# Order of the weights' and the hidden tiles' parts, and the bank waits, in the feed-forwards of a two-model kernel

### Which function is being tuned?

```python
def swiglu(h, w_gate, w_up, w_down):             # first model, F = 2816
    return (jax.nn.silu(h @ w_gate) * (h @ w_up)) @ w_down
x = x + 0.5 * mx[2] * swiglu(modulate(rms_norm(x), mx[0], mx[1]), *ffn1)
...
def swiglu_2(h, w_gate, w_up, w_down):           # second model, F = 2752
    return (jax.nn.silu(h @ w_gate) * (h @ w_up)) @ w_down
x = x + 0.5 * swiglu_2(rmsnorm(x, ffn1_norm[l]), ffn1_w_gate[l], ffn1_w_up[l], ffn1_w_down[l])
...
x = x + 0.5 * swiglu_2(rmsnorm(x, ffn2_norm[l]), ffn2_w_gate[l], ffn2_w_up[l], ffn2_w_down[l])
```

### Which lines change?

In the deferred feed-forwards the hidden parts of an up chunk (`hid_hi` on ScalarE, `hid_lo` on VectorE) are no longer made at the end of that chunk's turn, but in the next chunk's turn, behind the weights' parts that are made there. In the other feed-forwards their place stays. In all feed-forwards TensorE no longer waits for all eight banks ahead of the down stage, but for each at the first product that goes to it.

```diff
 # pe_ffn, run
                             for p in "AAAAVVVV":
-                                j = pe.take(p)
-                                pe.wait_ge(freed[p][j % 4], pe.opens(j, p))
-                                jobs.append((p, j))
+                                jobs.append((p, pe.take(p)))
...
                             done = last and q == len(tiles) - 1
+                            if hidden_at + q == 0:
+                                pe.wait_ge(freed[p][j % 4], pe.opens(j, p))
                             ins = products(banks[p][j % 4][:, 0:n], w, (r, q, slice(t * P, t * P + P)),
 # act_ffn
+            def hidden_hi(w, q, at):
+                act.wait_ge(v_a, act.next(v_a))
+                act.eng.activation(hid_hi[0:w, at, 0:n], hid32[0:w, q, 0:n], ACT.Copy).then_inc(a_v, 1)
...
                         act_hi(act, 1 + (b[i + 1] if i < len(chunks) - 1 else b[0]), 1)
                     act.job["chunk"] += 1
                     act.job["split"] += 1
+                    for q, (_, w) in enumerate(behind):
+                        hidden_hi(w, q, at)
+                        at += 1
+                    behind = tiles if gain and kind == "up" else []
...
-                    if kind == "up":
+                    if kind == "up" and not gain:
                         for q, (_, w) in enumerate(tiles):
-                            act.wait_ge(v_a, act.next(v_a))
-                            act.eng.activation(hid_hi[0:w, at, 0:n], hid32[0:w, q, 0:n], ACT.Copy).then_inc(a_v, 1)
+                            hidden_hi(w, q, at)
                             at += 1
 # vec_ffn
+            def hidden_lo(tiles, at):
+                for q, (_, w) in enumerate(tiles):
+                    v.wait_ge(a_v, v.next(a_v))
+                    v.eng.tensor_tensor(hid_lo[0:w, at + q, 0:n], hid32[0:w, q, 0:n], hid_hi[0:w, at + q, 0:n].bitcast(F32),
+                                        ALU.subtract).then_inc(v_self, 1)
+                    v.wait_ge(v_self, v.next(v_self))
+                v.eng.sem_inc(v_pe, 1)
...
                         vec_lo(v, 1 + (b[i + 1] if i < len(chunks) - 1 else b[0]), 1)
                     v.job["chunk"] += 1
                     v.job["split"] += 1
+                    if behind:
+                        hidden_lo(behind, at)
+                        at += len(behind)
+                    behind = tiles if gain and kind == "up" else []
...
-                    for q, (_, w) in enumerate(tiles):
-                        v.wait_ge(a_v, v.next(a_v))
-                        v.eng.tensor_tensor(hid_lo[0:w, at, 0:n], hid32[0:w, q, 0:n], hid_hi[0:w, at, 0:n].bitcast(F32),
-                                            ALU.subtract).then_inc(v_self, 1)
-                        v.wait_ge(v_self, v.next(v_self))
-                        at += 1
-                    v.eng.sem_inc(v_pe, 1)
+                    if not gain:
+                        hidden_lo(tiles, at)
+                        at += len(tiles)
```

More of the change, by code:

```diff
@@ L651, in run @@
                 rows, turned = 0, 0
+                behind = []
                 for i, (kind, tiles) in enumerate(chunks):
```

### What did one profiled run look like?

The page is one execution under the profiler, slowest core; times in us unless marked ns, Lnnn a source line. Parts: engine busy times, 40 slices in busy tenths (PEclk is TensorE's granted clock), DMA queues, the critical chain, the costliest instruction groups (busy, mean ns, idle before and its releaser), DMA issues.

```text
span 3535.4 us, 50192 instructions
## 1 busy us (share of the span) xinstructions
PE 3253.6 (92%) x20636; PEld 2697.8 (76%) x20636; DVE 1690.4 (48%) x2360; ACT 1202.9 (34%) x1805; POOL 62.6 (2%) x27
## 2 busy tenths in 40 slices
PE   7999989988999999999999999999589999996898
PEld 4787757555888788886648999978489999784798
DVE  2222358763333333333464556625645666256465
ACT  4222233553222332223254444322234434222343
POOL 0000012000000000000000000001000000010000
PEclk8999989999999999999999999999699999996999
DMA  6544311562222222222204545422034444320343
GB/s 274 197 155 155 132 59 60 212 230 83 96 95 95 84 95 96 95 96 95 96 1 167 178 158 179 167 107 73 1 143 170 165 169 178 108 73 1 135 175 108
DMA packets 60727, 437.99 MB, mean 124 GB/s; under 512 B 6752, under 2 KB 8032, under 8 KB 8160
## 3 DMA queue, kind: packets, MB, share of 16 engines
q1 hardware_dynamic: 59216, 424.70, 32.9%
q0 software_dynamic: 576, 7.26, 0.5%
q10 hardware_dynamic: 720, 2.91, 0.2%
HBM read 433.78 MB, written 1.05 MB: 123 GB/s over the span
## 4 chain that ended last, share of the span: by engine, by line
PE 77%; DVE 13%; ACT 6%; issue 2%; DMA 2%; DVEq 0%; SPq 0%; ACTq 0%
PE bankV L544 28%; PE bankA L544 23%; PE bankA L477 13%; PE bankV L477 4%; DVE w_lo L414 2%; ACT w_hi L408 2%; PE bankA L383 2%; DVE arena L914 2%; DMA ring<-in_stream 2%; PE bankA L1053 1%; PE bankV L1016 1%; ACT arena L331 1%; PE bankV L1717 1%; PE bankA L1042 1%; DVE arena L748 1%
## 5 line engine op out<-in xcount | busy, mean ns | idle before, releaser
L414 DVE TENSOR_TENSOR w_lo<-ring,w_hi 128x2048 fp32r<-128x2048 f32 x264 | 605.2, 2292 | 902.6 <-ACT w_hi L408 901.7
L408 ACT ACTIVATE w_hi<-ring 128x2048 fp32r<-128x2048 f32 x264 | 503.4, 1907 | 541.1 <-PE bankA L544 412.9
L544 PE MATMUL bankA<-h_hi,w_lo 128*128 128x256 f32 (+2 forms) x1408 | 464.3, 330 | 42.9 <-DVE h_lo L456 29.8
L544 PE MATMUL bankV<-h_hi,w_lo 128*128 128x256 f32 (+2 forms) x1408 | 459.4, 326 | 20.2 <-DVE w_lo L414 20.2
L544 PE MATMUL bankA<-h_lo,w_hi 128*128 128x256 f32 (+2 forms) x1408 | 460.3, 327 | 0.0
L544 PE MATMUL bankA<-h_hi,w_hi 128*128 128x256 f32 (+2 forms) x1408 | 459.8, 327 | 0.0
L544 PE MATMUL bankV<-h_lo,w_hi 128*128 128x256 f32 (+2 forms) x1408 | 454.2, 323 | 0.0
L544 PE MATMUL bankV<-h_hi,w_hi 128*128 128x256 f32 (+2 forms) x1408 | 454.2, 323 | 0.0
L544 PEld LDWEIGHTS bankA<-h_hi,w_lo 128*128 128x128 f32 (+1 forms) x1408 | 270.9, 192 | 76.1 <-issue 35.6
L477 PE MATMUL bankA<-hT,ring 128*128 128x256 f32 (+2 forms) x1168 | 300.3, 418 | 12.6 <-ACT hT L331 6.2
L544 PEld LDWEIGHTS bankV<-h_hi,w_lo 128*128 128x128 f32 (+1 forms) x1408 | 265.8, 189 | 51.8 <-DVE w_lo L414 27.3
(11 more groups left out here) (277 smaller groups left out, 4659.7 us busy)
## 6 DMA issues: line engine op xcount, KB each, us to landing
ring<-in_stream SPq DMA_DIRECT2D x404, 1024.0 KB, 4.8
shared<-in_tab POOLq DMA_DIRECT2D x1, 2144.0 KB, 11.4
xT<-in_xT ACTq DMA_DIRECT2D x1, 2048.0 KB, 17.1
arena<-in_bias POOLq DMA_DIRECT2D x1, 2048.0 KB, 8.5
pk<-in_pack POOLq DMA_DIRECT2D x1, 1613.0 KB, 11.1
shared<-in_tab POOLq DMA_DIRECT2D x1, 1280.0 KB, 14.4
out<-hT SPq DMA_DIRECT2D x1, 1024.0 KB, 4.5
const<-in_const ACTq DMA_DIRECT2D x1, 513.0 KB, 5.7
```

The source lines that it names most:

```text
L408: act.eng.activation(w_hi[:, sp % 2, :], ring[:, c % WEIGHT_SLOTS, :], ACT.Copy).then_inc(hi_made, 1)
L414: v.eng.tensor_tensor(w_lo[:, sp % 2, :], ring[:, c % WEIGHT_SLOTS, :], w_hi[:, sp % 2, :].bitcast(F32), ALU.subtract).then_inc(used[c % W ...
L544: ins = pe.eng.matmul(out, l[wc], r, start=start and q == 0, stop=stop and q == 2)
```

### What were the times without the change?

| quantity | before |
|---|---|
| time, median of 3 | 3544.5 us (3540.59 to 3545.23) |
| profiled execution: time, span | 3537.15 us, 3535.4 us |
| granted TensorE clock, mean | 0.96 |
| TensorE busy | 3253.6 us (92%) |
| VectorE busy | 1690.4 us (48%) |
| ScalarE busy | 1202.9 us (34%) |
| chain that ended last, TensorE | 77% |
| chain that ended last, VectorE and ScalarE | 13% and 6% |
| `w_lo` by VectorE (L414), 264 times | 605.2 us, 2292 ns of one |
| `w_hi` by ScalarE (L408), 264 times | 503.4 us, 1907 ns of one |

### What was expected?

Where the change acts, TensorE was taken as the limit. Saving 25 us ahead of up chunks and 25 us at down stages gave 50 us at most, 47 taken: 3497 us, range 3482 to 3521.

### Did it help?

Run time went down by 1.5%.

The changed kernel took 3489.15 us in the median (3488.36 to 3493.63), against 3544.74 us (3540.59 to 3545.23) for the kernel before beside it: a ratio of 0.9848, with a 95% interval from 0.9831 to 0.9865, or 55.6 us less. The profiled execution took 3493.63 us.

What follows compares the result with a forecast made beforehand.

Steps and rivals of the forecast that it cites:

- The stall ahead of the up chunks: Deferred feed-forwards: about 0.77 us lost before each up chunk, 32 times, 25 us, removed by the new order.
- That step: On VectorE, the up weights' lower half runs late, 2136.98 to 2139.27, because it stands behind the hidden tiles' lower parts.
- The waits ahead of the down stages: TensorE's all-bank waits, 12 and 10 times, 10.8 us each group, vanish; with 0.15 us refill each time, 25 us.
- The two terms: 25 us ahead of up chunks plus 25 us at down stages, summed to 50 us at most, 47 taken.
- No new stall: Hidden parts end near 2138.2, before the second gate tile is full, so the next weights are hardly later.
- The forecast way to a slower kernel: Hidden parts ahead of gate scaling delay next gate's weights, 1.7 us in 44 pairs, about 3,570 us; slower 0.04.

### Why was the prediction right, and where it was not?

**The main cause.** TensorE bounded the feed-forwards and lost, counted between the starts of its products, about 0.8 us ahead of 29 up chunks in the four deferred feed-forwards (those of the second model), whose weights' parts were made late, behind the hidden tiles' parts, on ScalarE and VectorE; and 1.1 to 1.4 us ahead of 22 of the 24 down stages of all eight feed-forwards, and 2.5 us ahead of the other two, where it waited for all its banks at once. That is 55 us, and the change took all but 1.5 us of it away: in the deferred ones the pair of a gate and an up chunk went from 12.28 to 11.52 us, which is its 96 products at 0.12 us. The eight feed-forwards together took 51.5 us less in the traces, of 55.6 us between the medians (3544.74 to 3489.15 us). 3497 us with a range of 3482 to 3521 us had been forecast, so the direction and the size held, the size in part by luck, as the terms below show.

**The stall ahead of the up chunks: its size held, its cause was put on the wrong engine.** The prediction counted 32 stalls of 0.77 us, 25 us. There were 29, 23.2 us between the starts of products, and with the new order alone, and the old bank waits, the deferred feed-forwards took 22.7 us less. The three that were counted too many stand at the first such pair of three feed-forwards: there the gate chunk ahead had just waited 2.28 us, ran about a third of its 48 products 0.21 us apart, at a granted clock of 0.50 (1.2 GHz, the lower of the two levels), and took 7.3 us where such a chunk else took 5.8 us, so the up weights were in time. The prediction said that the lower half of the weights (`w_lo`) was late because on VectorE it stood behind the hidden tiles' lower parts (`hid_lo`). That step failed. The trace of the kernel before already showed it, in the idle time written beside the late instruction at 2136.98: VectorE had been free for 1.30 us and was waiting for ScalarE's copy of the weights (`w_hi`). ScalarE's timeline of the kernel before, around that instruction:

```profile
2134.14 0.42 ACT L687 ACTIVATE hid_hi<-arena 128x256 fp32r<-128x256 f32 x1 [3.93 <-DVEq L751]
2134.73 0.42 ACT L687 ACTIVATE hid_hi<-arena 128x256 fp32r<-128x256 f32 x1 [0.17 <-DVEq L751]
2135.05 1.90 ACT L408 ACTIVATE w_hi<-ring 128x2048 fp32r<-128x2048 f32 x1
```

ScalarE stood idle for 3.93 us at the head of its queue, for a hidden tile that VectorE had yet to make. The copy of the weights behind it could have begun once the gate chunk had its first product, at 2132.89; it began at 2135.05. In the changed kernel the same copy begins 0.38 us after the gate chunk's first product (2119.78 against 2119.40). The Trainium skill says in "PSUM — Partial Sum Buffer", section "Engine vs sequencer instructions", that the queues of ScalarE and VectorE are strictly first in, first out; this trace agrees, with 3.93 us of idle ScalarE ahead of a copy that waited for nothing but its place.

The runs weigh the two engines. With the bank waits changed and, of the order, ScalarE's alone, the deferred feed-forwards took 769.5 us; with the bank waits alone 787.6 us, with everything 755.2 us. With VectorE's order changed instead of ScalarE's they took 810.6 us, more than the 791.1 us of before. So ScalarE's order was the first cause, and VectorE's becomes worth 14.3 us only once ScalarE's is changed; without that it makes the gate tiles later and costs 23.0 us against the bank waits alone.

**The waits ahead of the down stages: the mechanism held, the size was a little low.** TensorE waited there for all eight banks of PSUM at once. The prediction said that the late bank is needed only 18 products into the stage, so a wait at each bank's first product finds it free. No such wait is left in the changed kernel. It counted 22 waits, and with 0.15 us each for the refill of TensorE's pipeline 25 us. No run shows the 0.15 us: a wait of 0.90 us cost 1.13 us between starts, 0.23 us more. And there were 24 waits: two in the first feed-forward, which ended with a ScalarE copy out of a bank and so stand in another row, were left out. Together they gave 15.7 us in the first model's feed-forwards (twelve down stages, 1.3 us each on average) and 13.2 us in the deferred ones once the order was changed, 28.9 us.

**The two terms were added as if they were independent, and they are not.** The prediction summed them to 50 us. With the bank waits changed alone, the deferred feed-forwards gained 3.5 us and not 13.2 us: the down stage began earlier and then waited 0.62 us, twelve times, for its second chunk's weights. The sum was nearly right because both halves were made together, and because the first term was some 2 us too high and the second 4 us too low: that 50 us came so near to the 51.5 us of the feed-forwards is luck.

**No new stall came, as forecast.** In the changed kernel the hidden parts end at 2124.82, before the up chunk begins at 2125.16, and the next weights are in time. The forecast way to a slower kernel, gate tiles scaled later behind the hidden parts, did happen when VectorE's order was changed alone: the chunks that follow an up chunk then came late too, about 0.85 us each in 29 of them, where the prediction's price was 1.7 us in 44.

What stays open is the difference between the 51.5 us of the feed-forwards and the 55.6 us of the medians. The rest of the kernel, which the change does not touch, differed by up to 13 us between the profiled executions, so nothing is read into it.

### What carries over to other kernels?

When an engine that is two thirds idle makes another wait, look at what stands ahead of the late instruction in its queue, and follow the idle time written beside it to the engine that ended it: here VectorE's late subtraction led to ScalarE's copy, and that to another copy queued ahead of it which waited for something not yet due. Put the work that the bounding engine needs next first on every engine of its chain, since here one engine alone gave just over half of the gain of the order (18.1 of 32.4 us) and the other alone a loss. A wait moved to the first use of each buffer starts a stage earlier, and then the stage's second input may have to be earlier as well: in the deferred feed-forwards most of the gain otherwise came back as the next wait, in the others nothing did.

### What did the runs show that was not expected?

A short stall of TensorE costs more than its row of waits says. Ahead of an up chunk in the kernel before, the starts of two neighbouring products stood 0.80 us apart (2138.53 and 2139.33) and the next ones 0.22 us, where 0.12 us is the rule: 0.78 us were lost, and the row says 0.52 us:

```profile
2138.53 0.28 PE L544 MATMUL bankA<-h_hi,w_hi 128*128 128x256 f32 x1
2139.33 0.39 PE L544 MATMUL bankV<-h_hi,w_lo 128*128 128x256 f32 x1 [0.52 <-DVE w_lo L414]
2139.55 0.28 PE L544 MATMUL bankV<-h_lo,w_hi 128*128 128x256 f32 x1
```

The last product ahead of the stall is recorded with 0.28 us, which covers 0.16 us of the gap, and the second start behind it adds 0.10 us. Ahead of a down stage it was 1.13 us (1.18 and 0.19 us between starts) for a row of 0.90 us. Where ScalarE's order alone was changed, the 30 up chunks that lost about 0.36 us each hardly stand in the rows of waits at all (1.4 us in 5), so short stalls are better counted by the starts of the products.

Two copies of a hidden tile on ScalarE that wait for nothing ran as a pair in 0.70 us (at 2121.60 in the changed kernel), where two that followed a hidden tile each took from 2134.14 to 2135.15, 1.01 us, in the kernel before.
